# Expert stages over a fixed list of blocks, with the experts ranked by their tokens and the weights in 1 MB pieces

### What is the reference?

```python
# first block: 2 experts per token, D_EXPERT = 256
for e in range(N_EXPERTS):
    hid = jax.nn.silu(t @ w_gate[e]) * (t @ w_up[e])
    out = out + combine[:, e:e + 1] * (hid @ w_down[e]).astype(jnp.float32)
...
# second block: 4 experts per token, D_FF = 1024
    hb = x_pad[toks] @ w1[e] + b1[e]
    g_part = jnp.minimum(hb[..., ::2], SWIGLU_LIMIT)
    u_part = jnp.clip(hb[..., 1::2], -SWIGLU_LIMIT, SWIGLU_LIMIT)
    act = g_part * jax.nn.sigmoid(SWIGLU_ALPHA * g_part) * (u_part + 1)
    return act @ w2[e] + b2[e]
```

### What does the change do?

All experts are ranked by their number of tokens, except the first few (6 and 2), which keep their own number so that their weights are known beforehand. A fixed list gives each rank a block: W of 128 rows, T of 96 (an N of 64 and a Q of 32), N of 64 or Q of 32; a Q block's products use four groups of 32 columns of TensorE. The first stage has 5 W, 11 N and 16 Q, the second 4 W, 10 T and 18 N. Tokens beyond an expert's rows go to overflow blocks of 64 rows at the end, at least one of which always runs. The blocks of the list are unrolled. Weights go in pieces of 1 MB, in a fixed order, round 16 seats; the router phase sends the first 16. Rows and results have two buffers in place of one for each place of the pattern. The rows are written out from ACT's queue.

```diff
+GROUPS = {"W": 1, "N": 2, "Q": 4}
+ROWS = {"W": P, "N": HALF, "Q": QUARTER}
+PARTS = {"W": "W", "N": "N", "Q": "Q", "T": "NQ"}
+
...
+PLAN1 = Plan(6, "N" * 6 + "W" * 5 + "N" * 5 + "Q" * 16,
+             list(range(6)) + [r for n in range(5) for r in (16 + 3 * n, 17 + 3 * n, 6 + n, 18 + 3 * n, *((31,) if n == 4 else ()), 11 + n)], 24, 2, 1)
+PLAN2 = Plan(2, "TT" + "W" * 4 + "T" * 8 + "N" * 18,
+             [0, 1] + [r for n in range(4) for r in (14 + 2 * n, 15 + 2 * n, 6 + n, 2 + n)] +
+             [r for n in range(4) for r in (22 + 2 * n, 10 + n, 23 + 2 * n)] + [30, 31], 33, 8, 4)
+COLS = max(PLAN1.cols, PLAN2.cols)
+SPLITS = max(PLAN1.splits, PLAN2.splits)
...
-                for j in range(RING):
-                    sp.dma_start(k.ring[:, j, :], up[j, :, :]).then_inc(k.first_up[name][j], 16)
-                for i in range(NT):
-                    sp.wait_ge(s["tsb"], 2 * i + 2)
-                    sp.dma_start(k.a["rows"][i * P:(i + 1) * P, :], htok[:, i, :]).then_inc(s["sent"], 16)
+                for i, (kind, b, j) in enumerate(plan.ring_order()[:SEATS]):
+                    if i == SEATS - 2:
+                        sp.wait_ge(s["tmm"], 2 * NT)
+                    src = up[b * plan.ups + j, :, :] if kind == "up" else down[b * plan.downs + j, :, :]
+                    sp.dma_start(seats[i], src).then_inc(seat_in[i], 16)
                 sp.wait_ge(s["sent"], 16 * NT)
...
+                dve.scalar_tensor_tensor(order[:], k.ps[4][0:E, 0:E], 32.0, lead[0:E, :], ALU.mult, ALU.add)
+                dve.scalar_tensor_tensor(mine[:], k.ps[7][0:E, 0:1], 32.0, leadc[0:E, :], ALU.mult, ALU.add)
+                dve.drain()
+                dve.tensor_scalar(beats[:], order[:], mine[:, 0:1], None, ALU.is_lt).then_inc(s["beats"], 1)
...
-        return at_place(back // 4), u, back % 4
+    B, U, ND = plan.B, plan.ups, plan.downs
+    LP = U + ND
+    PER_UP = KT // U
+    FT = ff // P
+    PER_DOWN = FT // ND
+    ups = lambda part: 1 if bias is None else 4 // GROUPS[part]
...
+                owner = {b: b for b in range(plan.fixed)}
+                for i in range(SEATS, len(ring)):
+                    kind, b, j = ring[i]
+                    if b not in owner:
+                        owner[b] = expert(b)
+                        if bias is not None:
+                            load_block_bias(b, owner[b])
+                    sp.wait_ge(s["used"], i - (SEATS - 1))
+                    sp.dma_start(seats[i % SEATS], weights(kind, owner[b], j)).then_inc(seat_in[i % SEATS], 16)
+                over = lambda i, back: sp.value_load(t["table"][0:1, bass.ds(i + (plan.over_col - back), 1)], min_val=0, max_val=E - 1)
+                with sp.Fori(0, n) as i:
+                    e = over(i, 0)
+                    for j in range(U):
+                        sp.wait_ge(s["freed"], i * 2 + free(j))
+                        sp.dma_start(seats[(u0 + j) % SEATS], weights("up", e, j)).then_inc(seat_in[(u0 + j) % SEATS], 16)
                     if bias is not None:
...
-                for v in range(narrow):
+
+                def fetch(part, slot, at_, index):
+                    groups = GROUPS[part]
+                    src = k.a["rows"].rearrange("r (g d) -> (r g) d", g=groups)
+                    pool.indirect_dma_start(out=x[:, slot, at_:at_ + D // groups], out_offset=None, in_=src,
+                                            in_offset=bass.IndirectOffsetOnAxis(ap=index, axis=0)).then_inc(x_in[slot], 16)
+
+                def gather(b):
+                    for p, part in enumerate(plan.parts(b) if b < B else "N"):
+                        at_ = plan.col(b, part) if b < B else plan.over_col
+                        fetch(part, slot_of(b), 512 * p, t["index"][:, at_:at_ + 1])
+
+                def store(b):
+                    pool.wait_ge(s["y_sb"], b + 1)
+                    for p, part in enumerate(plan.parts(b)):
+                        rows, w = ROWS[part], D // GROUPS[part]
+                        to = k.a["xs"][plan.row(b, part):plan.row(b, part) + rows, :]
+                        for g in range(GROUPS[part]):
+                            pool.dma_start(to[:, g * w:(g + 1) * w], y[g * rows:(g + 1) * rows, slot_of(b), 512 * p:512 * p + w]).then_inc(y_out[slot_of(b)], 16)
+
+                gather(0)
+                gather(1)
+                for b in range(B):
+                    if b + 2 <= B:
+                        pool.wait_ge(s["x_mm"], b + 1)
+                        gather(b + 2)
...
+                def up_products(parts, first, turn, done):
+
+                    for kk in range(KT):
+                        j, i = divmod(kk, PER_UP)
+                        seat = seats[(first + j) % SEATS]
+                        if i == 0:
+                            pe.wait_ge(seat_in[(first + j) % SEATS], turn(j))
+                        w = seat.rearrange("p (k n) -> p k n", k=PER_UP)[:, i, :]
+                        todo = products(parts) if kk % 2 else products(parts)[::-1]
+                        for q, (p, part, r) in enumerate(todo):
+                            groups, rows = GROUPS[part], ROWS[part]
+                            per = 8 // groups
+                            at_ = 512 * p + kk % per * P + kk // per * rows
+                            for g in range(groups):
+                                c = columns_of(part, r, g)
+                                last = nc.tensor.matmul(k.ps[2 * p + r][g * rows:(g + 1) * rows, 0:c.stop - c.start], xt[:, at_:at_ + rows], w[:, c], start=kk == 0, stop=kk == KT - 1)
+                            if i == PER_UP - 1 and q == len(todo) - 1:
+                                last.then_inc(done, 1)
+                            elif kk == KT - 1:
+                                last.then_inc(s["up_mm"], 1)
+
+                def transpose_a(parts, ready):
+
+                    q = 0
...
+                    transpose_a(parts_of(b), lambda q: activated(b) + (q + 1))
+
+                x_block(0)
+                up_block(0)
+                x_block(1)
+                a_block(0)
+                for b in range(1, B):
+                    up_block(b)
+                    x_block(b + 1)
+                    down_block(b - 1)
+                    a_block(b)
                 with pe.Fori(0, n) as i:
```

More of the change, by code:

```diff
@@ L83, in columns, with __init__, parts, col @@
     return out, at
+GROUPS = {"W": 1, "N": 2, "Q": 4}
+ROWS = {"W": P, "N": HALF, "Q": QUARTER}
+PARTS = {"W": "W", "N": "N", "Q": "Q", "T": "NQ"}
+class Plan:
+    def __init__(self, fixed, kinds, order, most, ups, downs):
+        self.fixed, self.kinds, self.order, self.most = fixed, kinds, order, most
+        self.ups, self.downs, self.pieces = ups, downs, ups + downs
+        self.B = len(order)
+        assert sorted(order) == list(range(E)) == list(range(len(kinds))) and kinds[order[-1]] == "N" and order[:fixed] == list(range(fixed))
+        self.count = {"W": 0, "N": 0, "Q": 0}
+        self.number = []
+        for kind in kinds:
+            self.number.append({part: self.count[part] for part in PARTS[kind]})
+            for part in PARTS[kind]:
+                self.count[part] += 1
+        n = self.count
+        assert self.number[order[-1]]["N"] == n["N"] - 1
+        self.first_col = {"W": 0, "Q": n["W"], "N": n["W"] + n["Q"]}
+        self.first_split = {"W": 0, "Q": 4 * n["W"], "N": 4 * n["W"] + n["Q"]}
+        self.over_col = self.first_col["N"] + n["N"]
+        self.over_row = QUARTER * (self.first_split["N"] + 2 * n["N"])
+        self.cols = self.over_col + most + 1
+        self.splits = self.first_split["N"] + 2 * (n["N"] + most + 1)
+        self.rows = self.over_row + HALF * (most + 1)
+        self.u0 = self.up_index(self.B)
+    def parts(self, b):
+        return PARTS[self.kinds[self.order[b]]]
+    def col(self, b, part):
+        return self.first_col[part] + self.number[self.order[b]][part]
+    def row(self, b, part):
+        rank = self.order[b]
+        return QUARTER * self.first_split[part] + ROWS[part] * self.number[rank][part]
+    def up_index(self, b):
+        return 0 if b == 0 else self.ups + self.pieces * (b - 1)
+    def down_index(self, b):
+        return self.up_index(b + 1) + self.ups
+    def ring_order(self):
+        out = []
+        for b in range(self.B):
+            out += [("up", b, j) for j in range(self.ups)]
+            if b >= 1:
+                out += [("down", b - 1, j) for j in range(self.downs)]
+        return out
+    def params(self):
+        table = np.zeros((P, PARAMS), np.float32)
+        for rank, kind in enumerate(self.kinds):
+            parts = PARTS[kind]
+            start = [QUARTER * self.first_split[p] + ROWS[p] * self.number[rank][p] for p in parts]
+            w0, total = ROWS[parts[0]], sum(ROWS[p] for p in parts)
+            jump = start[1] - (start[0] + w0) if len(parts) == 2 else 0
+            table[rank] = w0, total, start[0], jump, self.over_row - (total + start[0] + jump)
+        return table
```

(172 more changed lines are left out.)

698 lines of the change are left out of this document (331 added, 367 removed).

### Where does the old version spend its time?

How to read it: one execution, slowest core, us unless ns; L and a number is a source line. 1 busy time by engine, 2 the same in 40 slices (tenths; PEclk the granted TensorE clock), 3 DMA queues, 4 the chain that set the end, 5 groups by cost and what they waited for, 6 DMA issues and landing times. The chain is left out here.

```text
span 2900.2 us, 30395 instructions
## 1 busy us (share of the span) xinstructions
PE 2590.4 (89%) x10846; PEld 1359.9 (47%) x10846; DVE 1124.6 (39%) x2204; ACT 474.6 (16%) x1025; POOL 376.6 (13%) x485
## 2 busy tenths in 40 slices
PE   7999788894988789989999968999999999999995
PEld 3446688642444355567644433333433334333433
DVE  5855565583111165538612053222222132222225
ACT  3212211111111131146211010000000000000002
POOL 0000234001222200018500001000000000000002
PEclk8996799796999899989999978999999999999996
DMA  8527600456999740020221038999999999999974
GB/s 321 214 99 262 202 1 1 160 207 245 406 424 424 304 178 32 0 88 2 76 103 58 0 147 328 405 427 428 425 419 427 417 426 421 416 425 426 421 320 154
DMA packets 123296, 742.47 MB, mean 256 GB/s; under 512 B 10184, under 2 KB 47560, under 8 KB 84504
## 3 DMA queue, kind: packets, MB, share of 16 engines
q1 hardware_dynamic: 105304, 682.40, 57.9%
q0 software_dynamic: 17904, 58.93, 5.3%
HBM read 674.18 MB, written 67.11 MB: 256 GB/s over the span
## 5 line engine op out<-in xcount | busy, mean ns | idle before, releaser
L1718 PE MATMUL bank<-ring,ex_xt 128*128 128x512 f32 x912 | 407.1, 607 | 25.0 <-ACT ex_xt L1796 19.0
L1718 PEld LDWEIGHTS bank<-ring,ex_xt 128*128 128x128 f32 x912 | 175.5, 194 | 244.6 <-issue 233.6
L1727 PE MATMUL bank<-ring,ex_xt 128*64 128x256 f32 (+1 forms) x1472 | 243.6, 483 | 17.9 <-ACT ex_xt L1796 16.3
L1765 PE MATMUL bank<-ex_spare,ex_at 128*64 128x512 f32 x544 | 219.2, 631 | 36.5 <-DMA hT<-in_down 36.5
L1765 PE MATMUL bank<-hT,ex_at 128*64 128x512 f32 x352 | 173.7, 651 | 0.0
L1727 PEld LDWEIGHTS bank<-ring,ex_xt 128*64 128x64 f32 x1472 | 107.9, 137 | 139.4 <-issue 101.3
L1727 PE MATMUL bank<-ex_spare,ex_xt 128*64 128x512 f32 x704 | 155.5, 594 | 2.4 <-issue 1.3
L1649 POOL DMA_DIRECT2D xs<-ex_yn x88 | 48.4, 550 | 763.1 <-DVE ex_yn L1865 757.2
L2081 PE MATMUL bank<-hT,ring 128*128 128x512 f32 x320 | 142.5, 599 | 3.9 <-ACT hT L2131 3.9
L1765 PEld LDWEIGHTS bank<-ex_spare,ex_at 128*64 128x64 f32 x544 | 63.9, 144 | 173.4 <-issue 171.2
L1810 ACT ACTIVATE ex_sg<-ex_hb 128x256 f32<-128x256 f32 x92 | 38.3, 416 | 643.4 <-DVE ex_hb L1852 643.4
(11 more groups left out here) (506 smaller groups left out, 3940.0 us busy)
## 6 DMA issues: line engine op xcount, KB each, us to landing
ring<-in_up SPq DMA_DIRECT2D x125, 2048.0 KB, 24.2
ex_spare<-in_up SPq DMA_DIRECT2D x44, 2048.0 KB, 25.0
ex_spare<-in_down SPq DMA_DIRECT2D x35, 2048.0 KB, 17.2
hT<-in_down SPq DMA_DIRECT2D x33, 2048.0 KB, 18.3
ex_spare<-in_down SPq DMA_DIRECT2D x33, 1024.0 KB, 17.5
xs<-rn SPq DMA_DIRECT2D x1, 32768.0 KB, 98.2
ring<-in_w_in SPq DMA_DIRECT2D x14, 2048.0 KB, 12.4
ring<-in_w_ada SPq DMA_DIRECT2D x12, 2048.0 KB, 8.0
```

The source lines that it names most:

```text
L1718: last = nc.tensor.matmul(k.ps[r][:, :], xt[:, kk * P:(kk + 1) * P], w[:, kk, :], **f)
L1727: last = nc.tensor.matmul(k.ps[r][o:o + HALF, 0:w.shape[-1]], xt[:, c:c + HALF], w, **f)
L1765: last = nc.tensor.matmul(k.ps[4][o:o + HALF, :], at[:, c:c + HALF], w(h)[:, f, cols(h)], start=f == 0, stop=f == FK - 1)
```

### What were the times without the change?

| | |
|---|---|
| time, median of 3 runs | 2906.77 us (2903.88 to 2915.92) |
| span of the profiled execution, first to last instruction | 2900.2 us |
| PE busy | 2590.4 us (89%) |
| DVE / ACT / POOL busy | 1124.6 (39%) / 474.6 (16%) / 376.6 us (13%) |
| bytes moved | 742.47 MB, mean 256 GB/s |
| hardware queue from SP | 682.40 MB |
| software queue from GpSimd | 58.93 MB |

### What was expected?

Both expert stages were taken as bound by transfers, with PE close behind. Savings in load, preload, rows and tail came to about 75 us, less 15 us for late gathers and overflow: 2845 us, range 2800 to 2890.

### What happened to the run time?

The kernel takes 2832.92 us (2827.46 to 2836.85), against 2907.86 us before on the same chip.

A forecast was written before the change was run, and what follows sets the result against it.

The forecast's parts named there:

- the load of one expert in the second stage: Second expert stage: one weight load fewer, 12.58 MB at 423 GB/s, saves 29.7 us if no more blocks overflow.
- has less to do than before: Expert stages: PE, close behind the transfers, gets less work; no time was given for it.
- The larger preload: Before each expert stage: 16.8 instead of 8.4 MB sent ahead takes off 19.8 us, counted as 10 us each.
- until the first piece has been used: Start of each expert stage: with all seats full nothing flows until then, an estimated 10 us.
- The rows: Narrower blocks gather and store about 6 MB less in the first stage, 2 MB in the second: 15 and 5 us.
- The tail: After the last piece: a 64-row instead of a 128-row product, some 5 us less.
- The 15 us taken off for late gathers and overflow: Deduction: narrow gathers landing after 10.7 us with two row buffers, and further overflow blocks at 7.4 or 29.7 us each.
- the sum of 75 us: Whole kernel: total gain forecast from load, preload, rows and tail, before 15 us were deducted.

### Why was the prediction right, and where its terms were not?

The main cause is bytes. Except in their first turns the expert stages move weights at the full rate of the DMA engines, 418 to 419 GB/s at a DMA share of 1.01 to 1.02, so the time follows what is loaded inside them: with another 18.7 MB of weights left out and all the work kept, the kernel took 2787.2 us, 45.8 us less than the 2832.9 us with the change, where the rate gives 44.6. The largest part of the gain is the load of one expert in the second stage: 34 loads of 12.58 MB became 33, and a 34th put back as an empty overflow block made that stage 32.5 us longer, where the prediction had 29.7.

That this gain could be had is due to the blocks of 96 rows. The prediction saw TensorE (PE) close behind the transfers, at 188 of 200 us, and said that it "has less to do than before". That was true, but no term of its sum says what the narrower blocks are worth. With the 96-row blocks as 128 rows and the 32-row ones as 64, the kernel took 2868.2 us: the second stage rose by 31.8 us, of which the additional rows explain 6, PE was busy in 200 of 200 us, and its waits for weights between 1780 and 2700 us fell from 47.8 to 4.0 us: the stage was then bound by TensorE. So 35 of the 75 us gained hang on the quarter blocks. An instruction of 512 columns took 0.433 us with the full width, 0.230 with two column groups and 0.128 with four, 3.4 times less than the full width. The Trainium skill, "TensorEngine Tiling (Array Packing)", section "Performance Considerations", gives four-fold column tiling for a stationary side of 32 columns; the 3.4 measured here stays somewhat below that.

Terms that were mis-sized, in the order of the prediction:

- The larger preload, counted as 10 us in each stage: 19.8 us of transfers less, minus 10 us "until the first piece has been used". With only half of it, as before, the stages were 8.9 and 3.7 us longer. The estimate of 10 us was near: the first refill went out 12.0 us into the second stage. What failed is the step behind it, that the transfers then run at their full rate. The 16 full seats hold them to the pace at which TensorE frees seats, in the second stage about 3 us a piece for a 96-row block (24.05 us for 8 pieces), and from 1750 to 1755 us the queue stood a second time (0 GB/s). In the first 57 us the rate was 237 GB/s, against 357 with half the preload, so 16 of the 20 us were lost again. The 3.7 us that were left are TensorE's earlier start: with the whole preload it began 4.5 us into the stage, with half of it 8.7 us, as its first rows landed later, beside the eight pieces still to be moved. Moving the bias load, for which the queue waited 14.2 us at its second stop, behind the weights changed nothing (1046.7 against 1046.4 us): the hole moved to 1760 us.
- The rows, counted as 15 and 5 us for 8 MB. The software queue, which carries them, moved 50.35 MB with the change and 58.93 MB before, 8.6 MB less. Their time was not isolated.
- The tail, counted as 5 us: in the second stage it was 17 us (30 to 13 us between the end of the transfers and the combine's first gather). Before, a wide block's up products, some 27 us, and its down products of 14 us came last; after, the last products follow each piece as it lands. In the first stage the tail grew by about 6 us, which was not looked into.
- A term that the prediction did not have: the size of the pieces, 1 MB in place of 2 MB. The rate fell from 423 to 419 GB/s in the second stage. With pairs of pieces as one transfer of 2 MB, 16 KB instead of 8 KB for each partition, it was 426 GB/s and the stage 11.1 us shorter (2820.4 us for the kernel). The Trainium skill, "DMA: Bandwidth & Descriptors", section "Bandwidth", asks for transfers of at least 1 MiB for three quarters of the peak. The trace goes further: with many in the queue at once, 1 MB pieces reached 98% of the rate of 2 MB pieces, and the last 2% were still worth 11 us.
- The 15 us taken off for late gathers and overflow. No block beyond the obligatory one overflowed, and gathers landed after 6.9 us, not later than before. PE still waited 8.4 us in all for rows in the first stage, behind its first block; what that cost was not tried.
- Another one not foreseen: the stretch between the stages, in code that was not changed, took 696.8 us in the trace after and 691.1 us in the one trace before, 5.7 us more. But the six traces of the kernels with one thing altered spread over 692.8 to 698.2 us there, so a loss of this size is not established, and its cause stays open.

In the second stage the terms as measured or read from the traces nearly close: 32.5 for the load, 3.7 for the preload, about 17 for the tail, an estimated 4 for rows beyond those of the load (from the 2 MB less that the prediction took, at 419 GB/s), less 11.1 for the pieces make 46 of 47.5 us. Only the load, the preload and the pieces come from runs of their own. In the first stage part of the gain was not in the prediction at all: before, with four up seats, the queue stood 18.2 us for a seat near the start, and the rate was between 118 and 301 GB/s from 710 to 730; with 16 seats and the same 8 MB sent ahead it was 412 to 424 GB/s at those times. At 201 GB/s on average, the 20 us lack some 4.3 MB, an estimated 10 us. No run changed the number of seats alone, so this cause is read from the traces and not shown.

That the sum of 75 us, before the deduction, meets the 74.9 us measured is luck in good part: the preload was worth 12.6 instead of 20 us and the smaller pieces cost 11 us, while the tail of the second stage and the additional seats gave more than was counted. The forecast itself came out 12 us off for the most part because the 15 us deducted found little to pay for.

### What carries over to other kernels?

In a stage that its transfers bind, count the bytes moved inside it and multiply by the measured rate; then check by the busy time of each form of instruction, and by its waits for data, how much slack the next engine has, since here 30 us of transfers less were about what TensorE could follow. A preload that fills every seat before the stage begins is worth only what the consumer frees early on: 8.4 MB more brought 3.7 us of 20 in the stage whose first blocks are slow, and those by an earlier start of TensorE. With many transfers outstanding (25.9 to 30.2 us from issue to landing) pieces of 1 MB came to 98% of the rate of 2 MB, and the rest was still 11 us of a stage, so try larger pieces where the seats allow.

### What was not expected of the hardware?

- The rate of this queue, full of outstanding transfers, differed with the piece: 418 to 419 GB/s with 1 MB (8 KB for each partition), 425 to 426 GB/s with 2 MB (16 KB) from 2000 us on, with about 16 MB of seats in both.
- Four column groups of 32 ran 3.4 times as fast as the full width for each instruction (0.128 against 0.433 us), two groups of 64 1.9 times (0.230 us).
- Two limits lay within 3% of each other in the same window: with one expert's bytes left out, PE was at 194 of 200 us and the transfers still at 411 GB/s.
